# States on ScalarE's queue, a later entry of the ring into the x rows' place, and x rows loaded instead of turned

## What was changed

The loads and stores of the states move from SyncE's instruction stream into ScalarE's; the store of a head's state comes 5 chunks after its V group instead of 10 or 16. The ring enters the place of `x_by_rows` 5 chunks after the last weighting chunk instead of 3. `x_by_rows` is loaded from a new input (the rows as they are, 280 x 2048 fp32) by three DMAs issued on SyncE's queue at chunk 14; the transposes and their 12 copies are gone. The order of the chunks before the convolution is changed: the same chunks, other places.

```diff
 ROUND_ORDER = (
-    "KKQKQKQQQKKQsKQKQGGsGGwGwGwGGwGwGwGwGw",
-    "VKVVVVVVVGGGGQKQQQOOKOOVVVVVVVVOOKOOK",
-    "OOsOKOQQKQQOKOGGsGGOOwGwGwGwGGwGwGwGwVVVVVVVV",
-    "GGGGOOOOVVVVVVVVOOOOOOOOOOOO",
+    "KKQKKQQKQQKQQsKKQGGsGGGwGwGwGwGwGwGwGwVVKVVVVVVGGGGQQQQOOKOOVKVVVVVVVOOKKOOKOsOQKQQQOKOOOOsOGGGwGGwGwGwGGwGwGwGwVVVVVVVVGGGGOOOOVVVVVVVVOOOOOOOOOOOO",
 )
...
-TURN_ROWS_AT = {n: (2 * (n - 2), 2 * (n - 2) + 1) for n in range(2, 2 + 2 * len(KEYS))}
...
-ROWS_GONE, WEIGHTED_GONE = (PARTS * n_ for n_ in (W_AT[-1] + 3, V_END[-1] + 11))
+ROWS_GONE, WEIGHTED_GONE = (PARTS * n_ for n_ in (W_AT[-1] + 5, V_END[-1] + 11))
...
                 if n == 1:
                     sp.dma_start(con[:, :], consts).then_inc(con_in, 16)
-                hd = ended(V_END, n, -5)
-                if hd is not None:
-                    if hd >= 2:
-
-                        sp.wait_ge(s_st[hd % 2], 16 * (hd // 2))
-                    sp.dma_start(state[:, hd % 2, :, :], s_in[hd]).then_inc(s_ld[hd % 2], 16)
-
-                hd = ended(V_END, n, 10 if n - 10 < V_END[-2] else 16)
-                if hd is not None:
-                    sp.wait_ge(s_new, DKB * (hd + 1))
-                    sp.dma_start(s_out[hd], state[:, hd % 2, :, :]).then_inc(s_st[hd % 2], 16)
+                if n == 14:
+                    for t, (k0, rows) in enumerate(KEYS):
+                        sp.dma_start(x_n[0:rows, t, :], x_rows[k0:k0 + rows, :]).then_inc(xn_in, 16)
...
+                hd = ended(V_END, n, 5)
+                if hd is not None:
+                    act.wait_ge(s_new, DKB * (hd + 1))
+                    act.dma_start(s_out[hd], state[:, hd % 2, :, :]).then_inc(s_st[hd % 2], 16)
+                hd = ended(V_END, n, -5)
+                if hd is not None:
+                    if hd >= 2:
+
+                        act.wait_ge(s_st[hd % 2], 16 * (hd // 2))
+                    act.dma_start(state[:, hd % 2, :, :], s_in[hd]).then_inc(s_ld[hd % 2], 16)
...
-                if n - 2 in TURN_ROWS_AT:
-                    for g in TURN_ROWS_AT[n - 2]:
-                        c, t = divmod(g, len(KEYS))
-                        rows = KEYS[t][1]
-                        act.wait_ge(xn_done, g + 1)
-                        act.copy(x_n[0:rows, t, KPC * P * c:KPC * P * c + KPC * P], k_bank[g % 2][0:rows, :]).then_inc(xn_set, 1)
...
-            def turn_rows(g):
-
-                c, t = divmod(g, len(KEYS))
-                k0, rows = KEYS[t]
-                pe.wait_ge(con_in, 16)
-                if g >= 2:
-                    pe.wait_ge(xn_set, g - 1)
-                for k in range(KPC):
-                    x = pe.transpose(k_bank[g % 2][0:rows, P * k:P * k + P], xk_raw[:, c, k, k0:k0 + rows], ident)
-                x.then_inc(xn_done, 1)
-
             def weighted_inputs(r, b):
-                pe.wait_ge(xn_set, 4 * len(KEYS))
+                pe.wait_ge(xn_in, 16 * len(KEYS))
                 pe.wait_ge(sc_m, 4 * (r + 1))
...
-                if n in TURN_ROWS_AT:
-                    for g in TURN_ROWS_AT[n]:
-                        turn_rows(g)
```

More of the change, by code:

```diff
@@ L177, in one, with hybrid_step @@
         return 1
-def hybrid_step(nc, w, xk, xq_in, consts, s_in, y_t, s_own, s_out, cs_out):
+def hybrid_step(nc, w, xk, x_rows, xq_in, consts, s_in, y_t, s_own, s_out, cs_out):
     ctx = ExitStack()
@@ L292, in state_bank @@
             return k_bank[0] if hd % PAIR and b == 0 else p_bank[V_MOVING[hd] % 2]
-        con_in, xq_in_s, xn_done, xn_set = sem("constants_in"), sem("x_own_in"), sem("x_rows_turned"), sem("x_rows_set")
+        con_in, xq_in_s, xn_in = sem("constants_in"), sem("x_own_in"), sem("x_rows_in")
         xk_in = [sem(f"x_keys_in{c}") for c in range(4)]
@@ L1242 @@
             "xk": features(rows).reshape(P, 4, KPC, NK).transpose(1, 0, 2, 3),
+            "x_rows": rows,
             "xq_in": features(np.concatenate([prompt[q0:q0 + NP_], sample], 0)),
```

## The computation

```python
proj = h @ w_in                          # retention: 2048 x (2*2048 + 2*4096)
q, k, v, g = jnp.split(proj, [RET_QK, 2 * RET_QK, 2 * RET_QK + RET_V], axis=-1)
scores = jnp.einsum('bhld,bhmd->bhlm', q, k) * dmask
out = (jnp.einsum('bhlm,bhmv->bhlv', scores, v)
       + jnp.einsum('bhld,bhdv->bhlv', q, S) * q_decay[:, :, None])
S_new = S * s_decay[:, None, None] + jnp.einsum('bhmd,bhmv->bhdv', k * k_decay[:, :, None], v)
...
h = layer_norm(alpha * h + (silu(g) * yn) @ w_out)
...
b_gate, c_gate, v, z = jnp.split(h @ w_conv_in, 4, axis=-1)
conv = sum(conv_w[j] * up[:, j:j + L] for j in range(CONV_WIDTH))
y = layer_norm(alpha * h + (silu(z) * b_gate * conv) @ w_conv_out)
```

## The kernel as it stood

| | |
|---|---|
| median of 3 runs | 761.06 us (757.7 to 773.49) |
| the profiled execution | 756.96 us |
| its span, slowest core | 754.8 us (cores 749.2 to 754.8) |
| busy: TensorE, VectorE, ScalarE | 668.4 us (89%), 610.9 us (81%), 492.5 us (65%) |
| moved by DMA | 231.89 MB, mean 307 GB/s |
| chain that ended last | PE 56%, DMA 18%, DVE 13%, issue 8%, ACT 2%, POOL 2%, SP queue 2% |

### One profiled run, no edit

One profiled execution on the slowest core, in us unless ns is written; L12 is line 12 of the kernel. 1 busy time (PEld: TensorE's weight loads), 2 busy tenths in 40 slices (PEclk: granted clock), 3 DMA queues, 4 the chain that ended last, 5 costly groups with the idle time before them and its releaser, 6 DMA issues.

```text
span 754.8 us, 10498 instructions; the slowest of 8 cores (749.2 to 754.8 us)
## 1 busy us (share of the span) xinstructions
PE 668.4 (89%) x3572; PEld 470.7 (62%) x3572; DVE 610.9 (81%) x893; ACT 492.5 (65%) x640; POOL 51.9 (7%) x42
## 2 busy tenths in 40 slices
PE   4899999998889999999797998969999877778775
PEld 4789777776646988677464986555654433333454
DVE  5767777888978889978588529989999988889975
ACT  4584637765766667666555335748979877778672
POOL 0000030022002110000022002100000000000000
PEclk9999999999999999999799999978999999999887
DMA  9998779999999999996999999999999999999990
GB/s 275 338 323 271 249 227 301 335 328 332 323 337 323 320 306 337 332 306 198 312 340 312 297 341 273 322 321 337 335 327 333 342 321 337 326 331 339 325 326 31
DMA packets 63988, 231.89 MB, mean 307 GB/s; under 512 B 7232, under 2 KB 7744, under 8 KB 63808
## 3 DMA queue, kind: packets, MB, share of 16 engines
q1 hardware_dynamic: 63792, 230.89, 93.7%
q10 hardware_dynamic: 144, 0.34, 0.2%
HBM read 226.12 MB, written 5.08 MB: 306 GB/s over the span
## 4 chain that ended last, share of the span: by engine, by line
PE 56%; DMA 18%; DVE 13%; issue 8%; ACT 2%; POOL 2%; SPq 2%; DVEq 0%; POOLq 0%; ACTq 0%
PE product L905 13%; PE product L896 13%; DMA w_raw<-w 9%; DVE w_lo L551 8%; DMA w_raw_weighted<-w 5%; PE keys L1012 4%; PE keys L943 4%; DMA w_raw_rows<-w 4%; PE keys L944 4%; PE keys L949 4%; PE turned L970 2%; POOL rstd L404 2%; PE product L1032 2%; ACT w_hi L432 2%; PE turned L963 1%
## 5 line engine op out<-in xcount | busy, mean ns | idle before, releaser
L551 DVE TENSOR_TENSOR w_lo<-w_raw,w_hi 128x1024 fp32r<-128x1024 f32 x287 | 339.4, 1219 | 59.1 <-ACT w_hi L432 58.7
L432 ACT CAST w_hi<-w_raw 128x1024 fp32r<-128x1024 f32 x287 | 290.5, 1050 | 76.5 <-DMA w_raw<-w 30.6
L905 PE MATMUL product<-w_lo,x_own_split 128*84 128x512 f32 x448 | 149.8, 416 | 25.7 <-DVE w_lo L551 24.8
L896 PE MATMUL product<-w_hi,x_own_split 128*84 128x512 f32 x448 | 147.8, 412 | 2.1 <-DVE x_own_split L770 1.6
L905 PEld LDWEIGHTS product<-w_lo,x_own_split 128*84 128x84 f32 x448 | 60.2, 154 | 96.1 <-DVE w_lo L551 77.7
L432 ACT CAST w_hi<-w_raw_rows 128x1024 fp32r<-128x1024 f32 x70 | 71.8, 1047 | 40.7 <-DMA w_raw_rows<-w 19.8
L551 DVE TENSOR_TENSOR w_lo<-w_raw_rows,w_hi 128x1024 fp32r<-128x1024 f32 x70 | 83.3, 1220 | 16.8 <-ACT w_hi L432 8.9
L896 PEld LDWEIGHTS product<-w_hi,x_own_split 128*84 128x84 f32 x448 | 65.7, 155 | 34.5 <-issue 6.4
L943 PE MATMUL keys<-x_keys_hi,w_hi 128*128 128x280 f32 x256 | 69.3, 299 | 11.2 <-ACT w_hi L432 9.7
L404 POOL TENSOR_TENSOR rstd<-var_eps,minus_half 42x1 f32<-42x1 f32 (+1 forms) x10 | 34.2, 3416 | 552.4 <-DVE var_eps L668 282.3
L944 PE MATMUL keys<-x_keys_lo,w_hi 128*128 128x280 f32 x256 | 68.2, 295 | 0.0
(11 more groups left out here) (131 smaller groups left out, 758.7 us busy)
## 6 DMA issues: line engine op xcount, KB each, us to landing
w_raw<-w SPq DMA_DIRECT2D x287, 512.0 KB, 9.0
w_raw_rows<-w SPq DMA_DIRECT2D x70, 512.0 KB, 18.5
w_raw_weighted<-w SPq DMA_DIRECT2D x48, 512.0 KB, 19.0
w_raw_rotated<-w SPq DMA_DIRECT2D x11, 512.0 KB, 18.9
state<-s_in SPq DMA_DIRECT2D x8, 512.0 KB, 6.7
s_out<-state SPq DMA_DIRECT2D x8, 512.0 KB, 11.8
x_keys_raw<-xk SPq DMA_DIRECT2D x4, 560.0 KB, 10.2
constants<-consts SPq DMA_DIRECT2D x1, 1159.5 KB, 16.9
```

What stands on the lines that cost most here:

```text
L432: act.copy(w_hi[:, q % SPL, :], w_raw(q)).then_inc(w_h, 1)
L551: TT(w_lo[:, q % SPL, :], w_raw(q), f(w_hi[:, q % SPL, :]), ALU.subtract).then_inc(w_l, 1)
L896: x = mm(out, rows_of(k0 + k), wh[:, k, :], start=(k0 + k == 0), stop=False)
L905: x = mm(out, rows_of(k0 + k), wl[:, k, :], start=False, stop=(k0 + k == KPC * GROUP_CHUNKS[kind] - 1))
```

## Forecast, written ahead of the run

The prediction took landing of the last byte plus a fixed tail as the bound, with TensorE limiting early. Terms 4 (rows) + 4 (ring) + 2 (states) + 2 (order) = 12 us gave 749 us from 761, range 740 to 759.

## Measured

New time over old: 0.9889, so faster.

The changed kernel takes 752.13 us (median of 5 runs, 749.37 to 762.91) where the kernel before, run beside it, takes 759.98 us (757.7 to 773.49). The ratio is 0.9889, with a 95% interval of 0.986 to 0.9918: 8.4 us, or 1.1%, faster. (Medians here are of all runs, ratios of those in which no die ran at a lowered granted clock, so a difference given in us is the ratio's.) The profiled execution spans 748.3 us on its slowest core (739.0 to 748.3 over the cores) where it spanned 754.8 us (749.2 to 754.8).

A forecast was written before the change was run, and what follows sets the result against it.

The forecast's parts named there:

- What bounds the kernel: Whole kernel: the end comes when the last byte has landed plus a fixed tail; DMA engines busy over the last third.
- The ring's term: 350 to 365 us: two chunks more of small ring cover the queue's 11.6 us wait for the last weighting; 4 us.
- The loaded rows: 60 to 130 us: transposes leave the chain, the 2.29 MB load falls into idle DMA time; net 4 of 12.0 us.
- The price of the transposes: Early, TensorE the limit: 12 groups of transposes lie on the chain at 0.87 us each, 10.4 us.
- The states' term: 365 us to after 420 us: SyncE's queue waits 26.0 us for state stores, DMA loses 2.2 us; 2 us won.
- The order's term: Chunks before the convolution: the reordering should smooth the key chunks; 2 us.
- The feared other side: From the rows' load at chunk 14: x rows delay the chunks behind by their full 6.8 us; part of the 766 us case.
- The fear beside it: ScalarE, now holding state waits, stalls the casts; part of the same 766 us case.

## Looking back

### Why the prediction was right, and which of its terms were not

The forecast, 12 us faster to 749 us from 761, held its direction and its range. The measured gain is 8.4 us. The main cause is the later entry of the ring into the x rows' place, 5 chunks after the last weighting instead of 3, which cuts the wait of the load queue for TensorE from 11.6 to 4.0 us: with only that number put back the changed kernel took 759.52 us, a ratio of 1.0018 (1.0 to 1.0037) to the kernel before, and with only that number changed the kernel before took 750.94 us, 0.9854 (0.9754 to 0.9954). That the sum came near is in part luck: the forecast gave 4 us to the ring and 8 us to the other three parts, and undone one at a time they are worth 9.8 us and 2.2 + 1.2 - 1.9 = 1.5 us.

- What bounds the kernel: held. The end is set by when the bytes have landed. From 560 to 700 us the DMA engines have no idle time in either kernel (46.58 and 46.70 MB in the mean core's 140 us), so what the middle wins in transfers the end keeps.
- The ring's term was the right mechanism and too small: 4 us forecast, 9.8 us measured by undoing it. The forecast read the idle DMA time only from 350 to 365 us of one core, 4.4 us. The dip starts earlier: on the mean core 8.2 us are idle from 335 to 365 us before, 0.2 us after and 6.0 us with the entry put back. The starved stretch also goes with a lower clock behind it: from 365 to 420 us TensorE's granted clock, as the mean of the cores, was 0.88 before and 0.89 with the entry put back, and 0.94 to 0.96 in the five kernels that enter 5 chunks late. On the slowest core of the kernel before it was 0.50 from 364 to 370 us, the lower of its two levels (1.2 GHz), after 6 us in which TensorE was busy for 3.37 us; in the changed kernel's it was 1.00. Putting the entry back costs 5.5 us from chunk 92 to chunk 96 and 1.8 us more up to chunk 112 on the mean core. How much of this the clock costs was not measured by itself.
- Why the wait costs so much: SyncE's queue stands still until TensorE has done its last weighting, while 9 buffers hold only the chunks issued before. With the entry put back the queue issues nothing for 12.0 us on every core, and the last load issued before has landed 8.1 to 10.6 us after the pause began, so the DMA engines run dry. In the changed kernel the pause is 4.1 us and that load lands after 6.8 to 9.5 us. The Trainium skill, in "DMA: Bandwidth & Descriptors", section "Anatomy of one DMA — SWDGE (gpsimd) path", says that any semaphore wait happens on the issuing sequencer before dispatch, and that the DMA engines just consume their queues; by that rule a blocked queue costs bandwidth only once it has run dry. The traces agree at both ends: 11.9 us of wait go with a DMA share of 0.56 from 350 to 365 us, 4.0 us of wait with 0.98. In between the edge is not sharp: with the entry 4 chunks late, a pause of 7.6 us on core 0, against 8.2 us until the last load had landed, left 2.4 us of DMA idle.
- The loaded rows: the step that failed is the credit of 4 us as time that reaches the end. The DMA idle time from 60 to 130 us did fall, from 12.0 to 5.4 us, but the 2.29 MB of rows fill it. With the transposes put back the kernel took 753.14 us, 0.9918 (0.9889 to 0.9947), so the part is worth 2.2 us with overlapping intervals: about half of the term, and not resolved. The price of the transposes was also read twice too high. The row of 0.87 us holds 8 transposes, which are two groups of four, so the 12 groups take 5.2 us and not 10.4 us, and 40 of the 48 transposes, 4.4 us, lie on the chain that ended last. They ran from 28 to 53 us, where the DMA share was 1.00 (20 to 60 us), and chunk 20 started at 94.2 us before and at 94.3 us after on the mean core: up to there nothing was won.
- The states' term had the wrong sign or none: 2 us forecast, and with the states back on SyncE's queue the kernel took 748.75 us, 0.9864 (0.9835 to 0.9893), 1.9 us faster, not resolved. The DMA idle time from 365 to 420 us, put down to the 26.0 us of waits for stores, did vanish: the mean core has 1.3 us before, 0.0 after and 1.6 with the states put back. The forecast's sum put at nothing what the move costs elsewhere, together with the new order: from 200 to 335 us the mean core's DMA engines were idle for 0.4 us before, 5.0 us after and 0.6 us with the states put back. The Trainium skill, "DMA: Bandwidth & Descriptors", section "Issuing engines are not separate DMA queues", says that issuing from several engines only saves time on the sequencer, since all run on the same 16 DMA engines; this case's runs agree so far that the second queue brought no gain.
- The order's term: 2 us forecast, 1.2 us measured (0.9905, 0.9877 to 0.9933, with the old order), not resolved.
- Together: undone one at a time the parts are worth 9.8 + 2.2 + 1.2 - 1.9 = 11.3 us, the whole change 8.4 us. With intervals of about 2 us on each, the times don't show an interaction.

The feared other side, that the rows' load delays the chunks behind it, did not come: chunk 20 started at the same time in both kernels. The fear beside it, that ScalarE with the state waits in its stream holds up the casts, points the right way, since the states back on SyncE's queue gave the transfers 4.4 us back from 200 to 335 us; that these waits are the cause is not shown.

What stays open: why the mean core loses 8.6 us between chunks 51 and 78 with the new order and the states on ScalarE's queue, against 4.0 us with the states put back and 2.7 us with the order put back. The idle DMA time from 200 to 335 us goes with it: 5.0 us, against 0.6 and 1.4 us, so both parts seem to be needed. The granted clock alone doesn't explain it. From 225 to 245 us the mean of the cores was 0.77 to 0.84 in the five kernels with the states on ScalarE's queue and 0.96 to 0.98 in the three with them on SyncE's, but the kernel with the old order is among the five (0.83). Why the states' queue goes with this clock was not tested; these are one execution of each kernel.

### What to carry to other kernels

When a ring of buffers grows into the place of something that is still read, the first load there makes the whole in-order queue wait for the last reader, and the loads behind it wait too. Place the entry so that the wait is clearly shorter than the time in which the loads issued already land; here two chunks later on a ring of 9 parts was worth 1.3%, while moving 16 DMAs to another queue, dropping 48 transposes and a new order together, without it, were worth nothing measurable (1.0018, 1.0 to 1.0037). Read the DMA share in windows of the length of the wait, over all cores: windows that cut the dip in two, on one core, gave half of its size.

### What the runs showed of the hardware

After a stall of the queue the first load came fast and the ones behind it slowly: before, the part of chunk 94 issued at 353.5 us landed at 356.7 us, the one of chunk 96, issued 2.3 us later, at 366.7 us. The restarted queue fills many new buffers in a burst, and each lands only in its turn, so the stall ends later for the consumer than for the queue. In the changed kernel the time from issue to landing grows in the same way, from 5.8 us for the first load behind the pause to 20.3 us for one issued 9.4 us later, but two more chunks had gone into the small ring before it.

TensorE's granted clock on the slowest core fell to 0.50 right after the starved stretch (364 to 370 us), while it was busy for 5.78 of 6 us, and the mean of the cores from 365 to 420 us was 0.88 against 0.94 in the changed kernel; so the clock is lower at a time when the data is there again.

The length of a wait says little without what is in flight. With the states on SyncE's queue and the late entry, the queue paused for 13.4 to 15.0 us and then for 9.6 to 11.6 us (all 8 cores), while the last load issued before landed 15.9 to 17.5 us and 12.7 to 15.0 us after the pause began; this cost the mean core 1.6 us of idle DMA time. A pause of 12.0 us, with the last load landed after 8.1 to 10.6 us, cost 6.0 us of idle DMA time and 9.8 us of the kernel's.
